# Expert gate and up weights loaded in 1 MB pieces of two k each, instead of 512 KB pieces of one k

### What does this kernel compute?

```python
def moe(xt, w_router, b_router, w_gate, b_gate, w_up, b_up, w_down, b_down):
    logits = (xt @ w_router + b_router).astype(jnp.float32)
    top_val, top_idx = lax.top_k(logits, TOP_K)
    top_w = jax.nn.softmax(top_val, axis=-1)
    ...
    def expert_block(args):
        xblk, e = args
        gate = xblk @ w_gate[e] + b_gate[e]
        up = xblk @ w_up[e] + b_up[e]
        gate = jnp.minimum(gate, SWIGLU_LIMIT)
        up = jnp.clip(up, -SWIGLU_LIMIT, SWIGLU_LIMIT)
        h = (up + 1.0) * gate * jax.nn.sigmoid(SWIGLU_ALPHA * gate)
        return h @ w_down[e] + b_down[e]

    yb = lax.map(expert_block, (xb, block_e)).reshape(P, D)
    y = jax.ops.segment_sum(yb.astype(jnp.float32) * row_w[:, None], row_tok, num_segments=T + 1)[:T]
```

### Which lines change?

Gate and up weights are asked for in pairs of k. One transfer covers two k of one matrix (1 MB); a pair is asked for once its second k has been used; TensorE waits for a pair at its first k. The bytes are the same, and so is the layout in DRAM and in the buffer: each row of 1024 floats is 4 KB.

```diff
@@ block.sync
-            for k in range(KT):
-                sp.dma_start(w_gu[:, 0, k, :], W_GATE[0, :, k, :]).then_inc(gu_in[k], 16)
-                sp.dma_start(w_gu[:, 1, k, :], W_UP[0, :, k, :]).then_inc(gu_in[k], 16)
+            for k in range(0, KT, 2):
+                sp.dma_start(w_gu[:, 0, k:k + 2, :], W_GATE[0, :, k:k + 2, :]).then_inc(gu_in[k], 16)
+                sp.dma_start(w_gu[:, 1, k:k + 2, :], W_UP[0, :, k:k + 2, :]).then_inc(gu_in[k], 16)
...
             with sp.Fori(0, NE - 1) as e:
                 last, after = last_item_of(sp, e), expert_at(sp, e + 1)
-                for k in range(KT):
-                    sp.wait_ge(gu_used, last * KT + (k + 1))
-                    sp.dma_start(w_gu[:, 0, k, :], rows_of(W_GATE, after, k)).then_inc(gu_in[k], 16)
-                    sp.dma_start(w_gu[:, 1, k, :], rows_of(W_UP, after, k)).then_inc(gu_in[k], 16)
+                for k in range(0, KT, 2):
+                    sp.wait_ge(gu_used, last * KT + (k + 2))
+                    for w, weights in enumerate((W_GATE, W_UP)):
+                        sp.dma_start(w_gu[:, w, k:k + 2, :],
+                                     weights[bass.ds(after, 1), :, k:k + 2, :].rearrange("o p k n -> p (o k) n")
+                                     ).then_inc(gu_in[k], 16)
@@ block.tensor, gate_up_of
                 for k in range(KT):
-                    pe.wait_ge(gu_in[k], loaded)
+                    if k % 2 == 0:
+                        pe.wait_ge(gu_in[k], loaded)
                     pe.wait_ge(xT_ready, m * KT + (k + 1))
```

### Where does the old version spend its time?

The page is one execution under the profiler, slowest core; times in us unless marked ns, Lnnn a source line. Parts: engine busy times, 40 slices in busy tenths (PEclk is TensorE's granted clock), DMA queues, the critical chain, the costliest instruction groups (busy, mean ns, idle before and its releaser), DMA issues.

```text
span 2392.6 us, 57077 instructions
## 1 busy us (share of the span) xinstructions
PE 2221.9 (93%) x21767; PEld 1176.8 (49%) x21768; DVE 1043.4 (44%) x1664; ACT 668.5 (28%) x1414; POOL 376.6 (16%) x491
## 2 busy tenths in 40 slices
PE   5999999998996599999999999999998999999982
PEld 3485765867454244545445454444443444444441
DVE  4154547445346344434434443443353444433334
ACT  5111222233344332222322222322232222222222
POOL 5000000000014212111111121111122112211111
PEclk9999999999997699999999999999999999999996
DMA  9112011126205294967979788888887897888864
GB/s 302 35 36 72 26 33 48 31 67 246 93 36 202 90 373 127 360 211 279 338 250 344 251 313 314 287 305 287 286 328 272 303 340 271 309 291 337 322 216 157
DMA packets 187702, 525.54 MB, mean 220 GB/s; under 512 B 20330, under 2 KB 68066, under 8 KB 187490
## 3 DMA queue, kind: packets, MB, share of 16 engines
q1 hardware_dynamic: 133874, 338.86, 37.7%
q10 hardware_dynamic: 36240, 134.29, 14.4%
q0 software_dynamic: 17536, 51.69, 9.6%
HBM read 486.21 MB, written 38.57 MB: 219 GB/s over the span
## 4 chain that ended last, share of the span: by engine, by line
PE 85%; DMA 6%; DVE 4%; issue 1%; ACT 1%; POOL 1%; ACTq 0%; SPq 0%; POOLq 0%; DVEq 0%
PE ps L1753 40%; PE ps L1786 19%; PE ps L1536 6%; PE ps L1637 5%; PE ps L1532 5%; DMA w_gu_e<-in_w_up_dram 4%; PE ps L1542 2%; PE ps L1593 2%; PE ps L1539 2%; PE ps L1615 1%; PE ps L1656 1%; PE ps L1508 1%; DMA w_down_e<-in_w_down_dram 1%; DVE box L1107 0%; DVE y_all L1460 0%
## 5 line engine op out<-in xcount | busy, mean ns | idle before, releaser
L1753 PE MATMUL ps<-w_gu_e,xT 128*32 128x512 f32 x9216 | 1007.7, 595 | 34.3 <-DVEq L1418 16.6
L1753 PEld LDWEIGHTS ps<-w_gu_e,xT 128*32 128x32 f32 x9216 | 355.9, 110 | 667.4 <-issue 667.1
L1786 PE MATMUL ps<-w_down_e,hT 128*32 128x256 f32 x9216 | 508.7, 380 | 13.4 <-ACT yrow L932 8.4
L1786 PEld LDWEIGHTS ps<-w_down_e,hT 128*32 128x32 f32 x9216 | 351.3, 110 | 181.8 <-issue 40.8
L1383 DVE STREAM_TRANSPOSE gu_t<-ps 128x1024 f32<-128x1024 f32 x94 | 111.9, 1229 | 639.4 <-PE ps L1753 639.4
L914 ACT ACTIVATE xT<-xr,fm 128x128 f32<-128x128 f32 x392 | 184.1, 490 | 569.0 <-PE ps L1753 544.6
L1369 DVE TENSOR_SCALAR yrow<-ps,slot_tab 32x256 f32<-32x256 f32 x376 | 181.3, 482 | 259.0 <-PE ps L1786 167.9
L932 ACT ACTIVATE yrow<-ps,slot_tab 32x256 f32<-32x256 f32 x384 | 179.4, 467 | 352.2 <-issue 235.9
L655 POOL DMA_INDIRECT xg<-xn_rows,idx_g x196 | 197.4, 1007 | 85.4 <-issue 47.6
L649 POOL TENSOR_TENSOR idx_g<-slot_tab,base_row 128x4 int32<-128x4 int32 x49 | 9.2, 189 | 1101.6 <-DVE xr L1405 1087.5
L1536 PE MATMUL ps<-hxT,w_ring 128*128 128x512 f32 (+1 forms) x384 | 142.5, 529 | 3.7 <-ACT hxT L802 3.7
(11 more groups left out here) (301 smaller groups left out, 1515.2 us busy)
## 6 DMA issues: line engine op xcount, KB each, us to landing
w_gu_e<-in_w_gate_dram SPq DMA_DIRECT2D x256, 512.0 KB, 10.7
w_gu_e<-in_w_up_dram SPq DMA_DIRECT2D x256, 512.0 KB, 11.6
w_down_e<-in_w_down_dram ACTq DMA_DIRECT2D x124, 1024.0 KB, 9.2
w_ring<-in_w_ada_dram SPq DMA_DIRECT2D x17, 1024.0 KB, 5.2
w_ring<-in_w_in_dram SPq DMA_DIRECT2D x20, 512.0 KB, 5.2
w_first<-in_w_ada_dram SPq DMA_DIRECT2D x7, 1024.0 KB, 12.2
x_all<-in_x_dram SPq DMA_DIRECT2D x2, 2048.0 KB, 10.6
w_out<-in_w_out_dram SPq DMA_DIRECT2D x8, 512.0 KB, 8.6
```

The lines of the kernel that those rows point to most:

```text
L1753: last = T.matmul(ps[j * GROUP:(j + 1) * GROUP, g, :].rearrange("p (w b f) -> p w b f", w=2, f=GROUP), xT[:, k, g * GROUP:(g + 1) * GROUP] ...
L1786: last = T.matmul(ps[j * GROUP:(j + 1) * GROUP, 4 + g // 2, g % 2 * QUARTER:(g % 2 + 1) * QUARTER], hT[:, g, k, :], w_dn[:, k, j * QUARTER ...
```

### How fast was the old version?

| | |
|---|---|
| median of 3 runs | 2397.28 us (2397.16 to 2398.49) |
| profiled execution, time | 2394.5 us |
| its span | 2392.6 us |
| TensorE busy | 2221.9 us, 93% |
| gate and up matmuls (L1753) | 1007.7 us busy, 9216 records |
| down matmuls (L1786) | 508.7 us busy, 9216 records |
| DMA moved | 525.54 MB, 220 GB/s over the span |
| share of TensorE in the chain that ended last | 85% |
| share of the `w_up` transfers in it | 4% |

### What was predicted before the run?

The prediction took TensorE as almost never idle, waiting only at ten expert changes for a bandwidth-limited refill. Waits growing 2.2 us ten times (22 us), plus 2 us for new waits, gave 2421 us, range 2408 to 2431.

### What happened to the run time?

Change in run time: +1.0%.

The kernel after takes 2421.91 us (median of 4 runs, 2414.95 to 2427.78), the kernel before in the same comparison 2397.22 us (2395.63 to 2398.49). The ratio is 1.010, with a 95% interval of 1.0078 to 1.0123: slower by 24.7 us. The profiled execution took 2420.28 us, its span is 2418.6 us, 26.0 more than before.

The account below looks back on a forecast made before the run.

Parts of the forecast that it names:

- The refill is limited by bandwidth, so its end moves with its start, by 1.0 to 1.7 us: At tight expert changes, the 8.4 MB refill (20.6 us at 408 GB/s) starts 1.7 us later; 1.0 to 1.7 us counted.
- The last pair is needed 0.9 us earlier: At each tight expert change, TensorE needs the last gate and up pair at k = 6, not k = 7, 0.9 us earlier.
- the change of expert that the prediction worked out: Expert change with requests from 1344.39 us; TensorE reaches the new weights at 1363.28 and waits 0.87 us for the last k.
- Each wait grows by 2.2 us, at ten changes, 22 us: Expert stage: later start and earlier need raise each wait from 1.1 to some 3.3 us, ten times, 22 us.
- A few further changes begin to wait, 2 us: Expert changes with one or two microseconds to spare may begin to wait for gate and up weights: 2 us.
- Larger transfers bring no higher rate, so they give nothing back: Gate and up refill: same bytes in the same 4 KB rows, so no higher rate; halved requests save nothing.
- The rival: Larger transfers shorten the 20.6 us refill by over 3 us, the ten waits vanish, 2390 us; faster by over 0.2%: 0.05.

### Why was the prediction right, and what in it was wrong?

The prediction said 2421 us, by waits for gate and up weights that grow at the changes of expert. The kernel took 2421.9 us, 24.7 more than before. The cause holds. The refill, the load of the next expert's gate and up weights into their one buffer, is now asked for in pairs of k (1 MB pieces). A pair is asked for only when its second k has been used, 1.7 us later than its first was asked for before, and it must be there when its first k is needed. In the profiled execution TensorE's waits for the `w_up` transfers rose from 11.1 us to 29.2 us, and those 18.1 us are the larger part of the 23.5 us that the expert stage lost. With the later request alone, in the old pieces of 512 KB, the kernel lost 21.7 us (in its profiled execution 3.5 us were a wait for the tokens' activations, which no run ties to the request); with one wait per pair alone it lost 9.1 us; and with both in pieces of 512 KB, 35.1 us. With pieces of four k, 2 MB, it lost 133.6 us.

That the total came within 1 us was luck in part, because errors in its terms cancelled. Point by point:

- **The refill is limited by bandwidth, so its end moves with its start, by 1.0 to 1.7 us: held, a little less.** Five changes of expert have the same shape; in the kernel before, their waits end between 1370 and 1750 us. There the refill's last packet came 0.8 us later on average (42.0 against 41.2 us after the start of the gate-and-up phase that frees the weights), for requests 1.7 us later. The prediction reckoned with 20.6 us for the refill, at 408 GB/s throughout. From the first request to the last packet it took 25.4 us before and 24.4 after: in its first six us before, and in less than three after, it shares the DMA engines with the scatter of output rows (96 and 254 GB/s in all in two windows of 3 us before), so some of the late start costs nothing.
- **The refill of the down weights in the same stretch: left out.** At two changes, where TensorE did not wait before and waited 1.19 and 1.61 us after, it starts before the refill of gate and up has ended. In packets of the trace the two then move about 200 GB/s each, of 411 in all. For the same 1.7 us of later start the last packet came 2.0 us later in the kernel after, 3.0 with both changes in 512 KB pieces, and 4.6 with the later request alone in 512 KB pieces. This overlap was in the profile before and was not looked at. The Trainium skill says in "DMA: Bandwidth & Descriptors", section "Rules for kernel authors", that DMAs spread over several engines interleave on the same 16 DMA engines and gain no bandwidth; the trace agrees, with 201 and 219 GB/s side by side.
- **The last pair is needed 0.9 us earlier: held.** With the wait per pair alone, the wait at the change of expert that the prediction worked out went from 0.87 to 1.87 us. That this kernel lost 9.1 us, just the term's 0.9 us ten times, is a coincidence: the waits of before grew by 5.3 us in all, at seven changes, and four changes that had not waited did so for 3.5 us.
- **Each wait grows by 2.2 us, at ten changes, 22 us: wrong in both numbers.** The ten waits of before lay at seven changes; four of them belonged to one. A count of waits is not a count of places. At the five alike changes a wait grew by 1.6 us on average (0.8 by the later end, 0.9 by the earlier need). All seven lost 14.2 us, 10.5 by longer waits and the rest by the clock (below). At the one with four waits before (two after, near 1855 us) the refill ended 0.4 us earlier than before, counted from the start of the phase that frees the weights, and the kernel after gained 0.7 us.
- **A few further changes begin to wait, 2 us: too small.** Four lost time by it, 1.4, 1.6, 2.7 and 2.4 us, 8.1 together.
- **Stretches at half the clock: left out.** After three waits of 2.3 to 3.1 us at the alike changes the granted clock fell (0.62 in the window of 3 us around the end of the first of them), and the next 144 matmul records took 17.2 to 17.4 us instead of 15.66. With a fourth such stretch at 1860 us that is 6.6 us in the kernel after. Before there was one, of 2.9 us, after four waits in a row. So the clock took 3.7 us of the loss. The Trainium skill tells in "TensorE: Matmul & The Clock Gate", section "HAM oscillation — how this bites in real kernels", of a kernel in which waits for DMA between groups of matmuls send the clock to half; the trace agrees that waits come before each drop, though two waits of 2.1 and 2.4 us were followed by none.
- **Larger transfers bring no higher rate, so they give nothing back: wrong in the outcome.** The rate in the middle of the refill is indeed the same (404 to 423 GB/s before, 403 to 421 after). Yet with the same late requests and the same wait per pair, pieces of 512 KB took 2433.5 us and pieces of 1 MB 2421.9, so the size, or the order of the pieces that goes with it, won back some 10 us. In the profiled executions the last packet came 1.0 and 1.2 us earlier at the two changes where two refills share the DMA engines, and the stage was 4.6 us shorter; of this kernel with 512 KB pieces the profiled execution was the fastest, 5.5 us under its median. The rest up to 10 us is not traced to a place, and why size or order matters there is open. The Trainium skill advises in "DMA: Bandwidth & Descriptors", section "Bandwidth", at least 1 MiB per transfer for 75% or more of the peak, beside a table measured with GpSimd's queue. Here, on SyncE's queue, 512 KB pieces in a row already moved 404 to 423 GB/s, so the rule had little left to give and could not pay for the later start.

The rival, that larger transfers shorten the refill by over 3 us so that the waits vanish, fell: the refill's end came later at every change that waits but the one at 1855 us, and there only 0.4 us earlier.

The runs of the kernel after spread over 12.8 us, those of before over 2.9. Their mean granted clock ran from 0.964 (2427.8 us) to 0.969 (2415.0 us). That fits half-clock stretches that follow the longer waits in some executions and not in others, but it was not tested by itself.

### What carries over to other kernels?

In a buffer without a second copy, the piece in which it is refilled sets two times: how late the refill starts and how early its last part is needed. Where the refill is limited by bandwidth and has no slack, both can go onto the path (here 21.7 us for the later request alone, 9.1 us for the earlier need alone), so ask for each part as soon as it is free, and merge transfers only where neither time moves. Count the places that wait and not the waits, and look at what else the DMA engines will be asked for in the stretch into which a refill is pushed.

### What did the runs show of the hardware?

- Two queues that both had work got about 200 GB/s each, of 411 in all; one alone got all of it. A refill asked for 1.7 us later ended 2.0 to 4.6 us later where it ran into such a stretch, and 0.5 to 0.8 us later on average at five changes where it did not.
- In the kernel after, waits of TensorE of 2.27, 2.96, 3.07 and 3.17 us were followed by a stretch at the lower clock level that cost 1.5 to 1.7 us; waits of 2.10 and 2.36 us passed without. The length of the wait alone does not decide it: with the later request alone, a wait of 3.08 us (at 1221 us) was followed by none.
- Two waits in a row at the head of each pair of k, in place of one at each k, went with 26 small idle times of 5.6 us together that no semaphore explains; with one wait per pair they were 6, of 1.2 us (before: 4, of 0.8 us). The two versions took 2415.5 and 2407.5 us.
